# Splitting the weight stream of a transformer layer between two DMA queues

**Profiler page.** How to read it: one execution, slowest core, us unless ns; L and a number is a source line. 1 busy time by engine, 2 the same in 40 slices (tenths; PEclk the granted TensorE clock), 3 DMA queues, 4 the chain that set the end, 5 groups by cost and what they waited for, 6 DMA issues and landing times.

```text
span 1025.9 us, 11615 instructions; the slowest of 8 cores (1012.3 to 1025.9 us)
## 1 busy us (share of the span) xinstructions
PE 891.2 (87%) x4473; PEld 518.8 (51%) x4473; DVE 548.3 (53%) x610; ACT 485.3 (47%) x593; POOL 43.5 (4%) x48
## 2 busy tenths in 40 slices
PE   1956778998989987889989889999999999989886
PEld 0423447776766752325555545554545554445543
DVE  0263224411111114435457878787878887787875
ACT  1211114412112135433646567677766676666664
POOL 1200000000000021000103300000000000000000
PEclk9968888999999997899899989999999999999998
DMA  8899997999999998896369969999999999999993
GB/s 273 283 314 298 282 316 235 305 305 325 286 292 308 305 299 308 280 322 205 105 233 306 341 206 332 324 339 318 340 321 334 332 324 336 328 338 324 331 323 139
DMA packets 86425, 302.96 MB, mean 295 GB/s; under 512 B 9898, under 2 KB 12231, under 8 KB 86166
## 3 DMA queue, kind: packets, MB, share of 16 engines
q1 hardware_dynamic: 84738, 297.97, 89.2%
q0 software_dynamic: 1344, 4.01, 1.5%
q10 hardware_dynamic: 288, 0.23, 0.1%
HBM read 300.31 MB, written 1.93 MB: 295 GB/s over the span
## 4 chain that ended last, share of the span: by engine, by line
PE 55%; DMA 28%; ACT 7%; DVE 5%; issue 4%; SPq 1%; ACTq 0%; DVEq 0%
DMA RW<-in_weights 28%; PE PB L1242 13%; PE PB L1243 12%; PE PB L1244 12%; PE PB L1175 7%; ACT WH L579 4%; DVE WL L850 2%; PE PB L1252 1%; PE PB L1205 1%; PE PB L1288 1%; PE PB L1294 1%; PE PB L1435 1%; ACT RWS L582 1%; DVE X L1047 1%; DVE WX L850 1%
## 5 line engine op out<-in xcount | busy, mean ns | idle before, releaser
L579 ACT ACTIVATE WH<-RW 128x1024 fp32r<-128x1024 f32 (+2 forms) x376 | 384.9, 1031 | 307.0 <-DMA RW<-in_weights 303.1
L850 DVE TENSOR_TENSOR WL<-RW,WH 128x1024 fp32r<-128x1024 f32 (+1 forms) x338 | 410.4, 1227 | 164.1 <-ACT WH L579 160.6
L1242 PE MATMUL PB<-WH,H2H 128*68 128x512 f32 x352 | 143.6, 408 | 12.8 <-DVE WL L850 7.5
L1243 PE MATMUL PB<-WH,H2L 128*68 128x512 f32 x352 | 139.1, 395 | 0.0
L1244 PE MATMUL PB<-WL,H2H 128*68 128x512 f32 x352 | 139.1, 395 | 0.0
L1175 PE MATMUL PB<-RW,CS 128*32 128x512 f32 x768 | 108.5, 655 | 14.2 <-DMA RW<-in_weights 14.2
L850 DVE TENSOR_TENSOR WX<-RW,WH 128x776 fp32r<-128x776 f32 x32 | 30.9, 966 | 127.2 <-ACT WH L579 127.1
L1242 PE MATMUL PB<-WH,HH 128*128 128x388 f32 (+1 forms) x272 | 97.8, 360 | 0.0
L1243 PE MATMUL PB<-WH,HL 128*128 128x388 f32 (+1 forms) x272 | 94.5, 347 | 0.0
L1244 PE MATMUL PB<-WX,HH 128*128 128x388 f32 x256 | 89.1, 348 | 0.0
L1242 PEld LDWEIGHTS PB<-WH,H2H 128*68 128x68 f32 x352 | 48.8, 139 | 72.1 <-DVE WL L850 42.0
(11 more groups left out here) (231 smaller groups left out, 787.1 us busy)
## 6 DMA issues: line engine op xcount, KB each, us to landing
RW<-in_weights SPq DMA_DIRECT2D x520, 512.0 KB, 9.3
RW<-in_weights SPq DMA_DIRECT2D x32, 388.0 KB, 8.8
RW<-in_weights SPq DMA_DIRECT2D x16, 384.0 KB, 6.8
XP<-in_x_t SPq DMA_DIRECT2D x4, 896.0 KB, 14.0
G<-in_b_g SPq DMA_DIRECT2D x2, 512.0 KB
XO<-in_x_own_t SPq DMA_DIRECT2D x1, 664.0 KB, 6.2
SS<-in_gla_state POOLq DMA_DIRECT2D x1, 512.0 KB, 9.9
XTK<-in_x_own POOLq DMA_DIRECT2D x1, 512.0 KB, 4.9
```

The costliest lines, as they stand in the source:

```text
L579: a.activation(WH[s % HIS][:, 0:w], RW[n % RAW][:, 0:w], ACT.Copy).then_inc(S["w_hi"], 1)
L850: d.tensor_tensor(low(n)[:, 0:w], RW[n % RAW][:, 0:w], WH[s % HIS][:, 0:w].bitcast(F32), ALU.subtract)\
L1242: e.matmul(out, h[:, k, cols], wh, start=first, stop=False)
L1243: e.matmul(out, l[:, k, cols], wh, start=False, stop=False)
```

**Starting point.**

| what | value |
|---|---|
| time, median of 3 runs | 1034.12 us (1026.21 to 1041.72) |
| span of the profiled execution, slowest core | 1025.9 us (beside it: fastest of the 3 runs 1026.21 us) |
| spans of the 8 cores | 1012.3 to 1025.9 us |
| TensorE matmul busy | 891.2 us, 87% |
| VectorE busy | 548.3 us, 53% |
| ScalarE busy | 485.3 us, 47% |
| moved by DMA | 302.96 MB, mean 295 GB/s |
| chain that ended last | PE 55%, DMA 28%, ACT 7%, DVE 5%, issue 4% |

**Computes.**

```python
mod = jnp.dot(jax.nn.silu(c), w_ada[l]) + b_ada[l]
sh1, sc1, g1, sh2, sc2, g2 = jnp.split(mod[:, None, :], N_MOD, axis=-1)
h = rmsnorm(x, g_mix[l]) * (1 + sc1) + sh1
z = jnp.dot(h, w_in[l])
...
mix = jnp.concatenate([o_a, o_b, o_c], axis=-1).astype(x.dtype)
x = x + g1 * jnp.dot(mix, w_out[l])
h2 = rmsnorm(x, g_ffn[l]) * (1 + sc2) + sh2
gate, up = jnp.split(jnp.dot(h2, w_gu[l]), 2, axis=-1)
x = x + g2 * jnp.dot(jax.nn.silu(gate) * up, w_down[l])
```

**Change tried.** The load of a panel, with its waits unchanged, becomes a function. SyncE issues the panels of even number only. ScalarE issues those of odd number in its own queue: panels 1, 3 and 5 at its start, behind its two small loads and ahead of its first computation; and from then on panel n+7 at the head of its pass n, ahead of the high part of panel n+4. The buffers and all other work stay as they were.

```diff
+    def load_panel(e, n):
+
+        if n >= RAW and n - RAW in WIDE_PANELS:
+            e.wait_ge(S["w_lo"], lo_made(n - RAW)[1])
+            e.wait_ge(S["sampled"], WIDE_PANELS.index(n - RAW) + 1)
+        elif n >= RAW:
+            panel_done(e, n - RAW)
+        w = columns_of(n)
+        e.dma_start(RW[n % RAW][:, 0:w], ins["weights"][n][:, 0:w]).then_inc(raw[n % RAW], 16)
+
@@ -486,13 +496,8 @@
-            if n >= RAW and n - RAW in WIDE_PANELS:
-                sp.wait_ge(S["w_lo"], lo_made(n - RAW)[1])
-                sp.wait_ge(S["sampled"], WIDE_PANELS.index(n - RAW) + 1)
-            elif n >= RAW:
-                panel_done(sp, n - RAW)
-            w = columns_of(n)
-            sp.dma_start(RW[n % RAW][:, 0:w], ins["weights"][n][:, 0:w]).then_inc(raw[n % RAW], 16)
+            if n % 2 == 0:
+                load_panel(sp, n)
@@ -805,12 +810,16 @@
         a.dma_start(CIN[:, :, :], ins["c"]).then_inc(S["c_in"], 16)
         a.dma_start(CN[:, :], ins["consts"]).then_inc(S["const_in"], 16)
+        for n in range(1, RAW - 2, 2):
+            load_panel(a, n)
         a.wait_ge(S["c_in"], 16)
         a.wait_ge(S["cs_zero"], 1)
         copy(CS[:, :, 0:2], CIN[:, :, :], "c_silu", ACT.Silu)
         squares()
         a.wait_ge(S["const_in"], 16)
         for n, (b, i) in enumerate(PANELS):
+            if (n + RAW - 2) % 2 and n + RAW - 2 < N_PANELS:
+                load_panel(a, n + RAW - 2)
             if n + AHEAD < N_PANELS and n + AHEAD not in BESIDE_H2:
                 hi(n + AHEAD)
             if n == LAST[b]:
```

**Estimate beforehand.** It took the weight stream through the DMA engines to bound most of the kernel, TensorE only around the mixers. 1034 + 2 (late odd panels) + 3 (start), less perhaps 3 (early panels), gave 1036 us, between 1016 and 1062.

**After the run.** Change in run time: +7.3%.

The kernel became slower: 1108.93 us (median of 5 runs, 1103.29 to 1119.08) against 1034.12 us (1026.21 to 1041.72), a ratio of 1.073 with a 95% interval of 1.066 to 1.080. The profiled execution has a span of 1110.4 us where the one before had 1025.9. The bytes are the same: 302.95 MB against 302.96.

The account below looks back on a forecast made before the run.

Parts of the forecast that it names:

- the stream of panels bounds most of the kernel: Most of the span: DMA engines always busy from 640 to 880 us, about 1.6 us a panel; TensorE limits only around the mixers.
- The same bytes over the same engines, so nothing to win: Weight stream: the same bytes pass the same 16 engines, which leave no gap that a second queue could fill.
- the lead of an odd panel shrinks from 9.3 to some 5 us: Where DMA is the limit: an odd panel has four panel times, 6.3 us, less 1.0 us, instead of 9.3 us.
- the 1.0 us: Odd panel's lead: time of ScalarE's copy of the high part of panel n+3, subtracted from 6.3 us.
- The even panels keep their lead and cover most gaps, so I expect 0 to 5 us from this: DMA-bound part: later issue of odd panels costs 0 to 5 us; the sum took 2 us.
- 3 us for panels 7 and 9 behind the squares of x: Start: panels 7 and 9 wait behind ScalarE's squares of x, which wait for TensorE; an estimated 3 us lost.
- 3 us back for the early panels 1 to 5: Start: panels 1 to 5 being issued early gains perhaps 3 us.
- the issues fit into ScalarE's idle time: ScalarE is idle 36 us in 120, about 38 odd panels, 0.9 us for each issue.
- the strongest way to slower: Odd panels land late whenever ScalarE is held, 1.5 us at a few dozen block ends: about 1065 us; slower by over 2%: 0.25.

**Why the prediction was wrong.**

The prediction was 1036 us, in a range of 1016 to 1062, with no more than a quarter for a slowdown. The kernel took 1108.93 us.

The main cause of the outcome: ScalarE can issue an odd panel only when its program comes past a copy that waits for the panel four ahead, so in the FFN each odd panel is issued 0.03 us after that one has landed and lands 6.71 us later. Four panels per landing make 1.69 us a panel where the full DMA engines need 1.60; measured, 1.71. The landing takes that long because the late odd panel shares the engines with the even one in the other queue: in one queue, with the same late point, it took 6.22 us, and the kernel lost 2% instead of 7%. With the issue moved ahead by a single panel, and both queues kept, the kernel took 1050.35 us, against 1027.43 us of the kernel before on the same chip, and its last 183 panels were as fast as before (289.5 us against 290.4, and 312.9 with the odd panels one panel later).

- That the stream of panels bounds most of the kernel: right. It is the limit in the FFN, at a DMA share of 1.00 and 1.60 us a panel. This is also why the error was so dear: every microsecond that the engines have nothing to do is lost.
- The same bytes over the same engines, so nothing to win: right. With the odd panels of the last third in GpSimd's queue, issued on time, the engines moved 335 GB/s and the kernel took 1031.15 us, 1.004 of the kernel before on the same chip. By the Trainium skill, "DMA: Bandwidth & Descriptors", section "Issuing engines are not separate DMA queues", transfers started by several engines run on the same 16 DMA engines and interleave there. The traces agree: with two queues the engines moved 335 GB/s in the FFN, with one 329, both at a DMA share of 1.00.
- That the lead of an odd panel shrinks from 9.3 to some 5 us, because its issue stands behind ScalarE's copy of the panel four ahead: the mechanism was right and the size nearly so. The issue goes out together with the copy, not behind it, so the 1.0 us should not have been taken off; four panels at 1.6 us leave 6.4 us, and 6.71 was needed.
- "The even panels keep their lead and cover most gaps, so I expect 0 to 5 us from this": the step that failed. The lead was compared with nothing. Had it been held against the time in which a panel can land, the loop would have shown: from panel 201 on the kernel lost 49.5 us. The landing of 9.3 us in the profile before was the time in a line of some six panels; with about four in line it was still 6.7. And the even panels can't cover for an odd one. Every second panel is odd and TensorE takes them in order; in the kernel after the even ones landed early, 94% of them ahead of the odd one before them, and lay for 8.33 us instead of 4.19 in buffers that could not be filled again. With nine buffers that leaves fewer loads in flight, about 3.9 for 6.2, and the engines have gaps, at a share of 0.94.
- What I did not think of: two queues side by side make the late panel later. With the same late point but all panels in one queue the kernel took 1053.32 us, 1.021 of the kernel before on that chip; the odd panels landed in 6.22 us and the even ones in 7.46. In two queues, with each even panel issued only behind the odd one ahead of it, it took 1118.66 us, 1.077 of the kernel before on its chip, and both landed in 6.9 to 7.0 us. So of the 7% about 2% come from lateness alone and the rest from lateness together with sharing (3 us of it at the start, where the kernel with one queue sends no odd panel ahead of x). Sharing alone, tried in the last third, made the kernel at most 0.8% slower (1.004, 1.001 to 1.008). By the Trainium skill, "DMA: Bandwidth & Descriptors", section "Queues, rings and completion order", each DMA engine goes round the queues that have work, packet by packet; the equal landing times fit that.
- The start: a second step that failed, in the sign of one term. Estimated were 3 us for panels 7 and 9 behind the squares of x, and 3 us back for the early panels 1 to 5. Panels 0 to 36 took 97.8 us instead of 87.0. The wait behind the squares was of the kind that was foreseen: TensorE stood 4.27 us for panel 7. But the early odd panels were no gain but a loss: they went ahead of x and of panel 0, and that one was used up 4.8 us later than before.
- That the issues fit into ScalarE's idle time: right, 0.33 us each.
- The prediction named odd panels that are late whenever ScalarE is held as the strongest way to slower, but tied them to block ends and so put it at 1065 us. ScalarE is held at every second panel, by the arrival of the panels themselves.

What stays open: the kernel after loses 12 us in panels 37 to 200 too, where 119 of the 164 panels need no copy and 64% of the odd ones are issued within 0.5 us of their buffer being free. The run with one more panel of lead still loses 6 us there and the one with a single queue none (273.9 us), so two queues have a part in it; which one was not tried.

**What to carry to other kernels.**

A load that stands in an engine's program behind a wait for an earlier load of the same stream makes a loop: the stream can't be faster than one landing per so many tiles as lie between the two. Compute tiles ahead x time per tile, and compare it with the landing time, before moving an issue; keep the issue on an engine that has nothing to wait for, or give it one tile more. When the DMA engines are full, a second queue is no gain, and it takes away the order in which one queue serves the most urgent transfer first. A falling landing time beside a falling DMA share is a sign of too few loads in flight, not of a faster memory.

**What the runs showed of the hardware.**

- Two queues with work for the same engines level out the landing times: with the same late issue a pair of panels landed in 6.22 and 7.46 us in one queue, and in 6.98 and 6.92 us in two.
- GpSimd's queue kept up with SyncE's: 512 KB panels landed in 9.3 us against 9.0 us, at 335 GB/s in all, though one issue took GpSimd 0.53 us instead of 0.33.
- The landing time alone does not tell how well a stream is fed. In the run with one more panel of lead the cores of one die had a mean granted clock of 0.83 to 0.84 from 700 to 1000 us, and TensorE was busy there for 298.9 to 299.9 of 300 us; on the other die it was 0.94 to 0.97 and 281.6 to 285.5 us. The FFN panels went by at the same pace on both, 1.58 to 1.61 us each, at a DMA share of 0.99 to 1.00; but they landed in 6.1 to 6.8 us on the first die and in 8.3 to 8.5 us on the second (means of a core), and lay landed for longer on the first. On the first die TensorE itself had nothing left in hand.
